# Value products of a batch in two parts instead of four, in the attentions of two layers

**Trace summary.** How to read it: one execution, slowest core, us unless ns; L and a number is a source line. 1 busy time by engine, 2 the same in 40 slices (tenths; PEclk the granted TensorE clock), 3 DMA queues, 4 the chain that set the end, 5 groups by cost and what they waited for, 6 DMA issues and landing times.

```text
span 3242.0 us, 47911 instructions
## 1 busy us (share of the span) xinstructions
PE 3047.1 (94%) x17004; PEld 2459.2 (76%) x17004; DVE 1622.7 (50%) x2705; ACT 1040.6 (32%) x1850; POOL 1095.0 (34%) x634
## 2 busy tenths in 40 slices
PE   6998899999989898999989997999999999999997
PEld 4766688888878666889876765888877857688886
DVE  3466577753435664524246865433242357642423
ACT  4153411111133464322233234322223226532222
POOL 1262132323224222344443510444444401244443
PEclk9999899999999899999999998999999969999999
DMA  7202134433111002222221200322223100022222
GB/s 260 106 15 85 47 117 150 153 123 117 62 55 56 10 1 78 65 91 91 98 85 55 79 26 16 111 92 96 97 84 111 65 1 2 30 94 97 93 95 84
DMA packets 73196, 258.89 MB, mean 80 GB/s; under 512 B 9328, under 2 KB 11888, under 8 KB 70512
## 3 DMA queue, kind: packets, MB, share of 16 engines
q1 hardware_dynamic: 60256, 205.61, 19.1%
q10 hardware_dynamic: 12816, 51.65, 4.6%
HBM read 253.03 MB, written 2.10 MB: 79 GB/s over the span
## 4 chain that ended last, share of the span: by engine, by line
PE 84%; DVE 5%; issue 3%; ACT 2%; POOL 1%; ACTq 1%; DMA 1%; PEld 1%; POOLq 1%; SPq 0%; DVEq 0%; PEldq 0%
PE ps L852 58%; PE ps L818 7%; PE ps L2752 2%; PE ps L2766 2%; PE ps L2921 1%; DVE ps L398 1%; PE ps L2111 1%; PE ps L435 1%; PE ps L1123 1%; PE ps L1917 1%; PE ps L2985 1%; ACT w_hi L638 1%; PE ps L1922 1%; POOL w_lo L776 1%; PEld ps L852 1%
## 5 line engine op out<-in xcount | busy, mean ns | idle before, releaser
L776 POOL TENSOR_TENSOR w_lo<-w_raw,w_hi 128x1024 fp32r<-128x1024 f32 (+1 forms) x373 | 919.2, 2466 | 1738.7 <-ACT w_hi L638 1599.2
L638 ACT ACTIVATE w_hi<-w_raw 128x1024 fp32r<-128x1024 f32 (+1 forms) x373 | 386.3, 1038 | 1187.6 <-PE ps L852 988.4
L852 PE MATMUL ps<-h_hi,w_hi 128*128 128x258 f32 (+2 forms) x1824 | 328.7, 323 | 28.9 <-ACT w_hi L638 15.6
L852 PEld LDWEIGHTS ps<-h_hi,w_hi 128*128 128x128 f32 x1824 | 270.2, 192 | 64.8 <-ACT w_hi L638 17.6
L852 PE MATMUL ps<-h_lo,w_hi 128*128 128x258 f32 (+2 forms) x1824 | 317.9, 317 | 0.0
L852 PE MATMUL ps<-h_hi,w_lo 128*128 128x258 f32 (+2 forms) x1824 | 316.4, 316 | 0.0
L852 PEld LDWEIGHTS ps<-h_lo,w_hi 128*128 128x128 f32 x1824 | 269.0, 190 | 23.7
L852 PEld LDWEIGHTS ps<-h_hi,w_lo 128*128 128x128 f32 x1824 | 267.4, 190 | 23.8
L940 DVE CAST act_hi<-f_t 128x512 f32 (+1 forms) x88 | 167.5, 1903 | 12.5
L852 PE MATMUL ps<-hb_hi,w_hi 128*128 128x512 f32 x672 | 166.7, 390 | 1.8 <-issue 1.8
L852 PE MATMUL ps<-act_hi,w_hi 128*128 128x512 f32 (+1 forms) x660 | 153.2, 373 | 14.8 <-ACT w_hi L638 14.3
(11 more groups left out here) (358 smaller groups left out, 4988.0 us busy)
## 6 DMA issues: line engine op xcount, KB each, us to landing
w_raw<-in_ffn_in SPq DMA_DIRECT2D x176, 512.0 KB, 3.4
mod_row<-in_w_mod_rows ACTq DMA_DIRECT2D x64, 512.0 KB, 4.4
w_raw<-in_ffn_out SPq DMA_DIRECT2D x64, 512.0 KB, 3.4
w_raw<-in_ev_in SPq DMA_DIRECT2D x26, 512.0 KB, 3.4
w_raw<-in_ffn_out SPq DMA_DIRECT2D x32, 384.0 KB, 3.0
w_raw<-in_od_in SPq DMA_DIRECT2D x21, 512.0 KB, 3.5
mod_ring<-in_w_mod SPq DMA_DIRECT2D x8, 1024.0 KB, 14.1
wide_ring<-in_w_mod_wide ACTq DMA_DIRECT2D x8, 1024.0 KB, 4.8
```

The costliest lines, as they stand in the source:

```text
L638: act.activation(k.w_hi[:, s, 0:self.KT * P], k.w_raw[:, s, 0:self.KT * P], ACT.Copy).then_inc(k.sems["w_hi_ready"], 1)
L776: ins = pool.tensor_tensor(k.w_lo[:, s, 0:self.KT * P], k.w_raw[:, s, 0:self.KT * P], k.w_hi[:, s, 0:self.KT * P].bitcast(F32), ALU.subtract)
L852: ins = pe.matmul(k.ps[:, self.step * s + g, 0:t1 - t0], w[:, s, c * P:(c + 1) * P], h[:, c, t0:t1], start=(n == 0), stop=(n == len(parts) ...
```

**Timings so far.**

| what | value |
|---|---|
| median of 3 runs | 3240.83 us (3233.48 to 3243.44) |
| the profiled execution: time, span | 3243.81 us, 3242.0 us |
| mean granted clock of TensorE in it | 0.963 |
| TensorE matmul busy (PE) | 3047.1 us, 94% |
| TensorE weight load busy (PEld) | 2459.2 us, 76% |
| VectorE busy (DVE) | 1622.7 us, 50% |
| ScalarE busy (ACT) | 1040.6 us, 32% |
| GpSimd busy (POOL) | 1095.0 us, 34% |
| scores of these attentions (L2752, PE) | 97.4 us busy, 20.5 us idle before |
| value products (L2766, PE) | 70.5 us busy, 0.0 us idle before |
| first bank of transposes (L1917, PE) | 51.5 us busy, 3.8 us idle before |

**Task.**

```python
def dense_gqa_blocks(q, k, v):                      # layer 0: 8 query heads, 2 key heads, head size 64
    def one(qblk):                                  # a block of 128 queries
        s = jnp.einsum('bqkgd,btkd->bkgqt', qblk, k, preferred_element_type=jnp.float32) * scale
        p = jax.nn.softmax(s, axis=-1).astype(v.dtype)
        return jnp.einsum('bkgqt,btkd->bqkgd', p, v)
...
def window_gqa_blocks(q, k, v, k_ctx, v_ctx, sink): # layer 1: 16 query heads, 4 key heads
    def one(args):
        s_w = jnp.where(m[None, None, None], s_w, -jnp.inf)
        p = jax.nn.softmax(jnp.concatenate([s_w, s_c, s_s], axis=-1), axis=-1).astype(v.dtype)
        o = jnp.einsum('bkgqt,btkd->bqkgd', p[..., :BAND_LEN], vblk)
        o = o + jnp.einsum('bkgqt,btkd->bqkgd', p[..., BAND_LEN:BAND_LEN + C], v_ctx)
        return o
```

**Change tried.** In each batch the parts behind the first and the third of the next four units are dropped, and the parts behind the second and the fourth hold what both held. The waits that stood before the first part now stand before the second. The products, their order and all other instructions are the same.

```diff
@@ -1930,9 +1930,9 @@
             turn_round(j, u)
 
         def output(j, n, i):
-            if i == self.Z:
+            if i == self.Z or i % 2 == 0:
                 return
-            if i == 0:
+            if i == 1:
 
                 pe.wait_ge(S["pt_a"], self.gt(j, self.Z * (n + 1), "pt_a"))
                 pe.wait_ge(S["pt_b"], self.gt(j, self.Z * (n + 1), "pt_b"))
@@ -1940,7 +1940,7 @@
                 pe.wait_ge(S["o_free"], self.gb(j, n, "o_free", -1))
             products = self.pv(pe, k.ps[:, 6 + n % 2, :], j, n)
             part = lambda i: len(products) * i // self.Z // 2 * 2 if i < self.Z else len(products)
-            for product in products[part(i):part(i + 1)]:
+            for product in products[part(i - 1):part(i + 1)]:
                 ins = product()
             if i == self.Z - 1:
                 ins.then_inc(S["pv_ready"], 1)
```

**Forecast.** The prediction took TensorE to set the pace in the attentions of layers 0 and 1. 14 batches at +0.58 us (8.1 us) and layer 0's 1.7 us made about +10 us: 3251 us, range 3240 to 3261.

**After the run.** The kernel needs nearly the same time, 0.37% more.

| | before | after |
|---|---|---|
| median | 3241.57 us (7 runs, 3233.48 to 3243.44) | 3252.4 us (7 runs, 3250.55 to 3254.88) |
| ratio | | 1.0037, 95% interval 1.0027 to 1.0047 |
| profiled execution: span | 3242.0 us | 3250.6 us |
| mean granted clock | 0.963 | 0.964 |
| PE busy, over the span | 3047.1 us | 3036.7 us |

The kernel became 10.8 us slower, clear of the noise.

A forecast was written before the change was run, and what follows sets the result against it.

The forecast's parts named there:

- The main cause: Window attentions, layers 0 and 1: a step without products is short, so the next transposes wait for VectorE's chain from its scores.
- TensorE sets the pace: Attentions of layers 0 and 1: TensorE busy 19.97 of 20 us, so idle time can only be added, apart from small breaks.
- The third and fourth part in layer 1: Layer 1 window batches: transposes 0.48 us earlier, eight matmuls moved behind them cost about 0.85 us, +0.37 us.
- The first and second part in layer 1: Layer 1, behind the first step: TensorE already waits for the copy, so four narrow matmuls moved purely add 0.21 us.
- Layer 0: Layer 0 batches: transposes 0.73 us earlier against 0.85, +0.12 us a pair, two pairs, 7 batches, 1.7 us.
- The context's attention and the clock: Context attention: small, put at zero; the granted clock should stay.
- The sum: Whole kernel: 8.1 us from layer 1 and 1.7 from layer 0, about +10 us, forecast 3251 us.
- The case against it: VectorE's chain moves up, no waits; 48 removed groups save about 0.2 us each, 3231 us; faster by over 0.3%: chance 0.09.

**Why the prediction was right.**

**The main cause.** In these attentions a step without products is shorter than VectorE's chain. The chain begins when the step's scores are there, runs the row maximum, the inverse sum and the copy of the transposed tile, and the next step's transposes must wait for that copy. Joining the parts makes two such steps a batch. From the step's first scores to the end of the copy it took 2.50 us in layer 0 before and 2.49 after, whatever TensorE did meanwhile. TensorE's idle time ahead of these transposes rose from 3.8 to 24.6 us, and about half of that came back through fewer groups of products (PE busy 10.4 us less; the profile models the ends of matmuls, so the split is rough). What is left is the 10.8 us measured, 3241.57 to 3252.4 us.

**Shown by taking the wait away.** In layer 0, with the copy put ahead of the maximum on VectorE, two batches took 18.89 us with two parts and 19.71 with four; with the old order it was 20.25 and 19.71. The same change loses 0.54 us or gains 0.82, by the order of VectorE alone. In layer 1, with a maximum of 128 columns in place of 512 to 640, two parts cost 0.09 us in two batches in place of 1.32. There the sign turned in every other batch only (-0.19 and +0.28 us), since part of the wait was left. That the wait in layer 1 is for the copy and not for the exponentials rests on the profile: the idle time ahead of the scores was 20.5 and 20.4 us, unchanged.

**TensorE sets the pace.** The claim was that idle time can only be added. It holds for layer 0 (four parts take 19.71 us for two batches with the order of before, with the copy first and with the short maximum). In layer 1 it was slightly off: a shorter maximum took two batches from 17.38 to 16.76 us with four parts, so about 0.3 us a batch was VectorE's already. The prediction had seen a part of it, an idle 0.16 us ahead of the transposes behind the first part.

**The third and fourth part in layer 1.** Predicted +0.37 us a batch: the transposes 0.48 us earlier, 0.85 us of products moved behind them. With only this pair joined the batch took 0.45 us more. The terms hold one by one: in the batch that the prediction read, the transposes came 0.42 us earlier (2.53 us after the ones before, then 2.11) and the next ones 0.83 us later behind them (2.11, then 2.94). In the other kind of batch, which it did not read, this pair cost 0.60 us in the kernel after, and that is most of what was missing.

**The first and second part in layer 1.** Predicted +0.21 us as a pure addition behind a wait already there. That the wait was there is borne out: the step that lost its first part kept its length, 1.98 us in one kind of batch and 1.89, then 1.92, in the other. The size is less certain. By difference (0.66 less 0.45) it was 0.21; the steps of the kernel after give 0.22 and 0.08, a mean of 0.15.

**Layer 0.** Predicted +0.12 us a pair, 0.24 a batch; measured 0.27. For the third and fourth part the terms were right as well: 0.66 us earlier and 0.82 later, against 0.73 and 0.85. For the first and second part the number was right by luck. The prediction used the same terms, but the first part of layer 0 is the eight narrow products that spread the inverse sums; moving them brought the transposes 0.25 us forward and the next ones 0.40 us back.

**The context's attention and the clock.** Put at zero: 23.82 and 23.83 us. The mean clock was 0.963 and 0.964.

**The sum.** Predicted about +10 us and 3251 us; two joined pairs a batch cost 14 x 0.66 + 7 x 0.27 = 11.1 us by the steady batches (14 in layer 1, 7 in layer 0), the three stages as wholes took 9.8 us longer, and the time was 3252.4. The small rest is in the pair terms of layer 1.

**The case against it.** It was that VectorE's chain would move up with TensorE, so that no waits appear, and each of 48 removed groups would save about 0.2 us, 3231 us. The chain starts from the scores of the same step and kept its length, so the waits did appear. The saving was undersized: with the short maximum four groups a batch in layer 0 took 9.855 us and two 9.145, 0.35 us a group. Since the predicted terms were taken from start to start of the transposes, they held this saving already and stayed right.

**Not settled.** The profiled spans also differ in parts of the program that the change does not touch: the stretch from the context's attention to layer 1 was 812.5 us before and 807.6 after, at granted clocks of 0.97 and 0.98. Nothing here explains that. Whether two parts would be faster than before with a chain short enough in layer 1 too, and with all values kept, was not tried.

**To carry to other kernels.**

Work that a leading engine does between two of its waits is also the time in which the others catch up. Before joining or moving it, compare what is left up to the next wait with the chain of the engine it next waits for, from the event that starts the chain: here the short step of 1.1 to 1.4 us and the 0.7 to 0.8 us of the next scores ahead of the wait, 1.8 to 2.1 us together, against a copy that ends 2.5 to 2.8 us after the step's start. The price is then read from two rows, the end of that copy and the start of what waits for it, and a change of one engine's order is worth trying in only those stages where it doesn't delay the other results of that engine.

**What the runs showed of the hardware.**

A group of 64-column products between transposes and scores costs more than its stream: in layer 0 at a granted clock of 1.00, 0.35 us for each group that was joined to another. That is read from two kernels with the short maximum, whose batches took 9.855 us with four groups and 9.145 with two. The timeline shows it on both sides. In the kernel after, the weights of the scores load 0.33 us behind those of the second bank's transposes, and those of the products 0.52 us behind them, the first load after an idle 0.17 us:

```profile
201.70 0.36 PEld L1922 LDWEIGHTS ps<-ident,probs 128*128 128x128 f32 x3
...
202.03 0.76 PEld L2752 LDWEIGHTS ps<-keys,qs 128*128 128x128 f32 x4
...
203.56 0.36 PEld L1922 LDWEIGHTS ps<-ident,probs 128*128 128x128 f32 x3
...
204.08 1.49 PEld L2766 LDWEIGHTS ps<-pt,v_tok 128*64 128x64 f32 x16 [0.17 <-issue]
...
205.96 0.76 PEld L2752 LDWEIGHTS ps<-keys,qs 128*128 128x128 f32 x4 [0.39 <-ACT probs L2016]
```

That is 0.19 us ahead of a group. Behind it, the scores' weights load 1.88 us after those of the 16 products began; in the kernel before it is 1.02 us for 8:

```profile
201.75 0.63 PEld L2766 LDWEIGHTS ps<-pt,v_tok 128*64 128x64 f32 x8 [0.17 <-issue]
...
202.77 0.76 PEld L2752 LDWEIGHTS ps<-keys,qs 128*128 128x128 f32 x4 [0.39 <-issue]
```

So eight more products take 0.86 us, and a group costs 0.16 us beyond its products: 0.19 and 0.16 make the 0.35. The runs do not show which part of the engine takes this time.

A matmul busy time that is modelled hid this: between 1100 and 1120 us of the kernel before TensorE is busy for 19.97 of 20 us, breaks and all.

VectorE did nothing out of its order: its copy of a tile whose transposes were issued at 1113.60 started at 1114.87, directly behind the maximum and the inverse sum. By the Trainium skill, "TensorE: Matmul & The Clock Gate", table at the head of the page, VectorE's queue is strictly first in, first out, while TensorE may only pull weight loads ahead; the traces agree for VectorE, with these two starts.
